# Expert weights loaded in half pieces: two transfers of 4 KB rows in place of one of 8 KB rows

## The diff under test

Each load of a piece becomes two transfers, of columns 0 to 1023 and of columns 1024 to 2047 of all 128 rows. Both raise the same semaphore by 16, and TensorE waits for twice the count. The order of the pieces, the buffers, and what is waited for ahead of a load stay.

```diff
--- before.py
+++ after.py
@@ -430,9 +430,14 @@
                 n = c * CHUNK
                 return w_gu[e, :, n:n + CHUNK] if n < GU else w_down[e, :, n - GU:n - GU + CHUNK]
 
+            def halves(dst, src, done):
+
+                for lo in (0, CHUNK // 2):
+                    sp.dma_start(dst[:, lo:lo + CHUNK // 2], src[:, lo:lo + CHUNK // 2]).then_inc(done, 16)
+
             def load(b, c, e):
 
-                sp.dma_start(w_chunk[b][c], chunk_src(e, c)).then_inc(s_w[b][c], 16)
+                halves(w_chunk[b][c], chunk_src(e, c), s_w[b][c])
 
             sp.wait_ge(s_m3, TT)
             for c in (0, 2, 4):
@@ -476,7 +481,7 @@
                     sp.wait_ge(s_used, used + c + 2)
                     n = c * CHUNK
                     src = w_gu[bass.ds(e, 1), :, n:n + CHUNK] if n < GU else w_down[bass.ds(e, 1), :, n - GU:n - GU + CHUNK]
-                    sp.dma_start(w_chunk[b][c], src.rearrange("a p n -> (a p) n")).then_inc(s_w[b][c], 16)
+                    halves(w_chunk[b][c], src.rearrange("a p n -> (a p) n"), s_w[b][c])
 
             with sp.Fori(1, N_EXP // SETS) as i:
                 for b in range(SETS):
@@ -1787,7 +1792,7 @@
 
             with pe.Fori(0, N_EXP // SETS) as i:
                 for b in range(SETS):
-                    expert(pe.snap(i * SETS + b, min_val=0, max_val=N_EXP - 1), b, i * 16 + 16)
+                    expert(pe.snap(i * SETS + b, min_val=0, max_val=N_EXP - 1), b, i * 32 + 32)
             pe.wait_ge(s_more, 1)
             more = pe.value_load(more_i[0:1, 0:1], min_val=0, max_val=MORE)
             pair_stats(more + N_EXP)
```

## The program it belongs to

```python
def expert_block(args):
    xblk, e = args
    h = jax.nn.silu(xblk @ w_gate[e]) * (xblk @ w_up[e])     # w_gate, w_up: (32, 1024, 512)
    return h @ w_down[e]                                      # w_down: (32, 512, 1024)

yb = lax.map(expert_block, (xb, block_expert)).reshape(rows, d)
y = jnp.zeros((t, d), yb.dtype).at[buf_tok].add(yb * buf_gate[:, None].astype(yb.dtype), mode='drop')
```

## Where the time went without the edit

| what | before |
|---|---|
| median of 3 runs | 1087.47 us (1087.03 to 1089.07) |
| span of the profiled execution | 1085.3 us |
| TensorE matmul busy | 991.1 us (91%) |
| VectorE, ScalarE, GpSimd busy | 466.7, 292.8, 226.4 us |
| moved by DMA | 256.62 MB in 96896 packets |
| of it on the queue that loads the weights | 240.57 MB in 85024 packets |

### Profiler output for the unedited kernel

The page is one execution under the profiler, slowest core; times in us unless marked ns, Lnnn a source line. Parts: engine busy times, 40 slices in busy tenths (PEclk is TensorE's granted clock), DMA queues, the critical chain, the costliest instruction groups (busy, mean ns, idle before and its releaser), DMA issues.

```text
span 1085.3 us, 16685 instructions
## 1 busy us (share of the span) xinstructions
PE 991.1 (91%) x6132; PEld 456.4 (42%) x6133; DVE 466.7 (43%) x1037; ACT 292.8 (27%) x488; POOL 226.4 (21%) x336
## 2 busy tenths in 40 slices
PE   7999999999999999999998888889888988987774
PEld 3644466457447546644444333333333333322221
DVE  0696453463363454232326434444444444442333
ACT  1113322222232231200014233333333333322322
POOL 3000010010010001013115233333333333332322
PEclk9999999999999999999999999999999999999998
DMA  9432211220221120464655999999999999999992
GB/s 283 121 78 59 77 40 37 62 59 22 59 59 41 39 60 21 156 206 188 284 223 213 342 415 415 406 417 415 415 415 415 414 415 415 415 414 416 417 403 107
DMA packets 96896, 256.62 MB, mean 236 GB/s; under 512 B 17484, under 2 KB 62540, under 8 KB 72016
## 3 DMA queue, kind: packets, MB, share of 16 engines
q1 hardware_dynamic: 85024, 240.57, 58.2%
q0 software_dynamic: 11024, 13.20, 3.6%
q10 hardware_dynamic: 800, 2.15, 0.5%
HBM read 260.66 MB, written 21.23 MB: 260 GB/s over the span
## 4 chain that ended last, share of the span: by engine, by line
PE 51%; DMA 15%; SPq 12%; DVE 8%; issue 7%; POOL 4%; ACT 1%; POOLq 1%; ACTq 0%; DVEq 0%
SPq L479 12%; PE proj L1440 12%; PE proj L1399 11%; DMA y_rows<-const,raw 9%; PE proj L1619 5%; PE bank L1530 5%; PE bank L1608 5%; DMA pass_sb<-x_rows,raw 3%; DMA xT_sb<-w_gu 3%; PE bank L1748 2%; PE proj L1407 1%; POOL pass_sb L551 1%; POOL const L568 1%; PE proj L1418 1%; DVE arena L988 1%
## 5 line engine op out<-in xcount | busy, mean ns | idle before, releaser
L1440 PE MATMUL proj<-xT_sb,ring 128*128 128x512 f32 x384 | 182.1, 607 | 0.0
L1748 PE MATMUL bank<-arena 128*64 128x512 f32 x544 | 122.9, 596 | 20.1 <-DMA arena<-w_gu 11.0
L1399 PE MATMUL proj<-xT_sb,ring 128*128 128x512 f32 (+1 forms) x272 | 119.1, 594 | 0.0
L1440 PEld LDWEIGHTS proj<-xT_sb,ring 128*128 128x128 f32 x384 | 68.3, 189 | 68.3 <-issue 64.8
L1323 DVE TENSOR_TENSOR const<-bank,const 128x512 f32<-128x512 f32 x33 | 22.8, 691 | 157.0 <-DMA const<-y_rows,raw 157.0
L1748 PEld LDWEIGHTS bank<-arena 128*64 128x64 f32 x544 | 42.3, 136 | 100.4 <-issue 81.2
L1399 PEld LDWEIGHTS proj<-xT_sb,ring 128*128 128x128 f32 (+1 forms) x272 | 50.8, 188 | 64.6 <-issue 64.5
L831 ACT ACTIVATE pass_sb<-bank 128x256 f32<-128x256 f32 x33 | 12.7, 384 | 199.9 <-PE bank L1748 199.9
L1748 PE MATMUL bank<-gates,arena 128*64 128x512 f32 x256 | 57.4, 596 | 8.0 <-PE bank L1769 4.1
L517 POOL MEMSET arena<- 64x64 f32 x8 | 1.2, 146 | 291.7 <-DVE arena L1005 257.9
L1530 PEld LDWEIGHTS bank<-arena 64*64 64x64 f32 x1536 | 52.8, 134 | 18.2 <-ACT arena L726 9.1
(11 more groups left out here) (308 smaller groups left out, 1375.1 us busy)
## 6 DMA issues: line engine op xcount, KB each, us to landing
arena<-w_gu SPq DMA_DIRECT2D x64, 1024.0 KB, 25.1
gates<-w_gu SPq DMA_DIRECT2D x32, 1024.0 KB, 23.2
arena<-w_down SPq DMA_DIRECT2D x24, 1024.0 KB, 26.2
ring<-w_in SPq DMA_DIRECT2D x42, 512.0 KB, 3.9
gates<-w_down SPq DMA_DIRECT2D x16, 1024.0 KB, 25.0
xT_sb<-w_gu SPq DMA_DIRECT2D x16, 1024.0 KB, 27.2
branches<-w_down SPq DMA_DIRECT2D x16, 1024.0 KB, 27.6
ring<-w_gu SPq DMA_DIRECT2D x16, 1024.0 KB, 26.1
```

The source lines that it names most:

```text
L1399: ins = pe.matmul(proj[0:w, b, :], ring[:, slot, k, 0:w], xT_sb[:, k, :], start=(k == 0), stop=(k == KT - 1))
L1440: ins = pe.matmul(proj[:, gate_at["bank"], :], ring[:, gate_at["slot"], k, :], xT_sb[:, k, :], start=(k == 0), stop=(k == KT - 1))
L1748: ins = pe.matmul(bank[SLOTS * h:SLOTS * h + SLOTS, 0, :], xeT[:, k % 4, SLOTS * (k // 4):SLOTS * (k // 4) + SLOTS], gu[k // 2][:, k % 2, ...
```

## Forecast, written ahead of the run

The prediction took the DMA engines bringing in the experts' weights to bound the kernel from about 600 us on. It added 13.3 us of packet cost to 1087.5 us, giving 1101 us, between 1086 and 1115 us.

## Measured

The edit cost 1.1% of the run time.

The kernel became slower: 1099.22 us (median of 4 runs, 1098.38 to 1100.89) against 1087.58 us (median of 4 runs, 1087.03 to 1089.07). The ratio is 1.0107, with a 95% interval of 1.0095 to 1.0119: 11.6 us more.

What follows compares the result with a forecast made beforehand.

Steps and rivals of the forecast that it cites:

- the DMA stream bounds the experts' part: From about 600 us on, the sixteen DMA engines loading experts' weights are fully busy at 415 GB/s and set the end.
- doubled issues hide: In the weight reload, two issues of 332 ns per piece stay far below the 2.5 us a megabyte takes.
- a packet has a fixed cost: In each DMA engine, 9.9 ns per packet beside 75.0 ns per 2 KB, from 2 KB w_o and 8 KB weight rows.
- The term of the sum: In the saturated weight stream, 168 reloaded pieces gain 8 packets per engine at 9.9 ns: 13.3 us more.
- shorter waits of the gathers give nothing: Token gathers may wait less behind 4 KB packets, but passes end waiting for weights, so no gain was counted.
- The way to a faster kernel: 4 KB packets mix better with gathers, restoring 423 GB/s; 450 us of stream shrink 2%, ending about 1079 us; faster 0.12.

## Afterwards

### Why the prediction was right, and where it was off

The main cause of the 11.6 us is the number of DMA packets in a stream of weights that keeps all sixteen DMA engines busy and sets the end of the kernel. With rows of 4 KB in place of 8 KB that stream fell from 415 to 403 GB/s between 650 and 1050 us. With one transfer per piece, as before, but rows of 4 KB, the kernel took 1100.7 us, and the whole loss was there.

Point by point:

- That the DMA stream bounds the experts' part. Right. Between 650 and 1050 us the DMA engines were busy throughout, before and after, and the last needed weights landed 11.4 us later (1077.60 against 1066.23 us), which is the whole difference of the two profiled executions. Stretches with other loads kept their rates.
- That doubled issues hide. Right. The transfers are not the cost: 1100.7 us with the old number of them, against 1099.2 us for the change. The sync engine went on waiting for room in the queue.
- That a packet has a fixed cost, put at 9.9 ns from the rates of 2 KB and 8 KB rows. Right in kind, and near in size. With weights alone on the engines 1,048,576 bytes took 2.479 us at 423 GB/s before and 2.557 us at 410 after: 78.6 ns for 8 packets per engine, 9.8 ns each. That this comes so near to 9.9 is in part luck. Three kernels with rows of 4 KB ran at 410, 412 and 414 GB/s in the same 6 us, which gives 9.8, 8.3 and 6.7 ns; and the 2 us ahead of the stretch whose 386 GB/s the forecast used ran at 392, which would have given 8.2 ns and 11 us in all. The long stretch from 650 to 1050 us is the better measure: 9.4 ns, and 8.5 ns with rows of 2 KB (384 GB/s, 24 packets more per engine and piece). The cost goes with the packets and is not one of the place in DRAM: with each half piece contiguous there the kernel still took 1098.3 us. And it isn't the shallower queue, whose work fell from 28.0 to 13.7 us: with whole rows and at most five pieces in flight the landing took 13.4 us, and the kernel 1087.0 us, as before.
- The term of the sum, 168 pieces x 8 packets x 9.9 ns = 13.3 us, was a little too large, and a second term was missing. The last landing moved by 11.4 us and the time by 11.6. In the mix with the gathers, 415 and 403 GB/s give 2.527 and 2.602 us for 1,048,576 bytes, so 9.4 ns a packet and 168 x 0.075 = 12.6 us. The missing term is the end of the stream, where some engines run out before others: there the change lost about 2 us less than the kernel before (344 GB/s in the last 16 us ahead of the last landing, against 304). That leaves some 10.6 us of the 11.4; the rest stays open.
- That shorter waits of the gathers give nothing, as the passes end waiting for weights. Right in the result; but in the kernel before, TensorE waited for weights only behind 900 us, and until then for tokens. The gathers' landing fell from 6.7 to 6.1 us and TensorE was ahead at first; then it waited for weights. The passes, which are not the bound, got faster, and the bound took it back.
- The way to a faster kernel, that small packets mix better with the gathers and bring back 423 GB/s. It didn't happen: the mix lies 8 GB/s below the clean stretch before (423 and 415) and 7 after (410 and 403).

The Trainium skill, "DMA: Bandwidth & Descriptors", section "Why small descriptors are slow (HBM only)", tells of a fixed overhead of about 3 cycles for each packet in a DMA engine, beside one cycle for each 32 bytes, and of 32 bytes of descriptor data with each operation. By that rule a split costs time whoever issues it, and the runs agree in kind, at some 9 ns per packet. In size they don't: 3 cycles more on the 256 of 8 KB would be 1.2%, an estimate from that page, where the rate fell by 3% (415 to 403 GB/s). The same page's "Specifications" puts the least transfer for line rate at 512 B or more. Here rates still rose from 386 (2 KB) over 410 (4 KB) to 423 GB/s (8 KB), and the measurement decides.

### What to carry to other kernels

In a stream of loads that keeps the DMA engines full and ends last, count the packets: from 8 KB to 4 KB rows the rate fell by 3%, while one or two transfers for the same packets made no difference (1100.7 and 1099.2 us). Estimate the cost from two rates in the profile before, one of short and one of long rows, read over stretches as long as there are (those of 2 to 6 us here scattered by 1 to 2%), and multiply by the packets in the saturated stretch alone. Split a transfer by columns if it must be split: split by rows it cost over 100 us. Look at the work queued ahead (the time from issue to landing) beside the longest pause of the issuing engine: 7.5 us of work did not carry the stream over a pause of 5.7 us, and 13.7 us carried it over one of 7.1.

### What the runs showed of the hardware that was not expected

Two transfers of 64 partitions in place of one of 128, with the same 8 KB packets, ran at 223 GB/s in a clean stretch where whole pieces ran at 423, and the kernel took 1203 to 1420 us. The 223 GB/s are those of the slowest of four executions; the fastest must have streamed faster. The engines were all busy, so the loss is in what each of them did. The cause was not isolated, nor was the scatter explained. The Trainium skill, "DMA: Bandwidth & Descriptors", section "The descriptor swizzle", says that in a transfer to 128 partitions engines 0 to 7 write the ports of partitions 0 to 63 and engines 8 to 15 those of 64 to 127. If a transfer of 64 rows makes all sixteen engines write into one half, they share half of the ports; 223 of 423 GB/s fits that, the scatter doesn't by itself, and no run here shows which ports were written.

When each piece was loaded in four transfers, the sync engine issued nothing for 5.6 to 5.9 us at each of six turns of its reload loop. The queue then held 7.5 us of work, and still the DMA engines' busy share fell to 0.75; these dips make up some 15 of the 49.3 us which that version lost. With two transfers for each piece the pauses at the turns were 0.65 to 0.72 us. Why the longer loop turns so slowly is open.

At the end of the saturated stream the engines do not run out together. In the last 16 us ahead of the last awaited landing the kernel before moved 304 GB/s with the engines busy for 0.74 of the time, the change 344 (0.87), and the version with at most five whole pieces in flight 380 (0.94). What sets this was not tried by itself.
